# Five orders of work moved in a one-core decoder layer: key loads, gate loads, merge steps, x1 and the epsilon rows

**Profiler page.** One profiled execution on the slowest core, in us unless ns is written; L12 is line 12 of the kernel. 1 busy time (PEld: TensorE's weight loads), 2 busy tenths in 40 slices (PEclk: granted clock), 3 DMA queues, 4 the chain that ended last, 5 costly groups with the idle time before them and its releaser, 6 DMA issues.

```text
span 3026.2 us, 45940 instructions
## 1 busy us (share of the span) xinstructions
PE 2894.3 (96%) x17461; PEld 2681.6 (89%) x17461; DVE 1384.2 (46%) x2423; ACT 801.3 (26%) x1948; POOL 803.1 (27%) x546
## 2 busy tenths in 40 slices
PE   7999999999999999999999996779999999999997
PEld 5989998899899889898989984339999999999997
DVE  5475556545564654122232325668643333333334
ACT  5442144224313430232322333212420000000004
POOL 3332233223332232321211200023032322322322
PEclk9999999999999999999999997889999999999999
DMA  5534334343424352111312228695011111111111
GB/s 176 170 108 158 102 113 153 99 135 112 159 69 153 102 171 95 45 43 43 87 50 80 57 61 232 200 287 197 22 56 42 42 49 42 42 49 42 42 53 64
DMA packets 334101, 302.46 MB, mean 100 GB/s; under 512 B 26320, under 2 KB 302336, under 8 KB 332328
## 3 DMA queue, kind: packets, MB, share of 16 engines
q1 hardware_dynamic: 249464, 243.09, 26.2%
q10 hardware_dynamic: 84456, 56.93, 6.3%
HBM read 250.81 MB, written 102.91 MB: 117 GB/s over the span
## 4 chain that ended last, share of the span: by engine, by line
PE 88%; DVE 3%; DMA 3%; issue 2%; ACT 2%; POOL 1%; ACTq 1%; SPq 0%; DVEq 0%; POOLq 0%
PE ps L2127 24%; PE ps L2129 23%; PE ps L2128 23%; PE ps L2388 2%; PE ps L2272 2%; PE ps L2409 2%; PE ps L2330 1%; PE ps L2493 1%; PE ps L2327 1%; PE ps L2400 1%; PE ps L2279 1%; PE ps L2278 1%; PE ps L2477 1%; DMA wraw<-in_w_out_dram 1%; PE ps L2534 1%
## 5 line engine op out<-in xcount | busy, mean ns | idle before, releaser
L2127 PE MATMUL ps<-hH,wH 128*128 128x368 f32 (+1 forms) x2208 | 743.5, 337 | 7.5 <-ACT ssdc L924 2.2
L2129 PE MATMUL ps<-hH,wL 128*128 128x368 f32 (+1 forms) x2208 | 724.6, 328 | 0.0
L2128 PE MATMUL ps<-hL,wH 128*128 128x368 f32 (+1 forms) x2208 | 724.4, 328 | 0.0
L759 POOL CAST wH<-wraw 128x1024 fp32r<-128x1024 f32 (+1 forms) x178 | 199.2, 1119 | 1618.7 <-PE ps L2129 1292.7
L2127 PEld LDWEIGHTS ps<-hH,wH 128*128 128x128 f32 x2208 | 416.7, 189 | 45.8 <-issue 36.3
L761 POOL TENSOR_TENSOR wL<-wraw,wH 128x1024 fp32r<-128x1024 f32 (+1 forms) x178 | 440.7, 2476 | 14.3
L2128 PEld LDWEIGHTS ps<-hL,wH 128*128 128x128 f32 x2208 | 417.1, 189 | 0.5
L2129 PEld LDWEIGHTS ps<-hH,wL 128*128 128x128 f32 x2208 | 416.4, 189 | 0.0
L2127 PE MATMUL ps<-mH,wH 128*128 128x368 f32 (+1 forms) x1128 | 371.2, 329 | 0.0
L2128 PE MATMUL ps<-mL,wH 128*128 128x368 f32 (+1 forms) x1128 | 370.1, 328 | 0.0
L2129 PE MATMUL ps<-mH,wL 128*128 128x368 f32 (+1 forms) x1128 | 370.0, 328 | 0.0
(11 more groups left out here) (394 smaller groups left out, 4613.6 us busy)
## 6 DMA issues: line engine op xcount, KB each, us to landing
wraw<-in_w_in_dram SPq DMA_DIRECT2D x92, 512.0 KB, 4.2
wraw<-in_w_up_dram SPq DMA_DIRECT2D x44, 512.0 KB, 3.8
ssdcr<-cum_scr ACTq DMA_DIRECT2D x32, 512.0 KB, 5.3
out_dram<-in_cache_kv_w_dram SPq DMA_DIRECT2D x16, 960.0 KB, 5.4
smkraw<-in_cache_kv_w_dram SPq DMA_DIRECT2D x45, 256.0 KB, 6.9
wraw<-in_w_down_dram SPq DMA_DIRECT2D x22, 512.0 KB, 3.6
smkraw<-in_cache_kv_w_dram SPq DMA_DIRECT2D x9, 1024.0 KB, 6.2
smvraw<-in_cache_kv_w_dram SPq DMA_DIRECT2D x35, 256.0 KB
```

The source lines that it names most:

```text
L759: pool.tensor_copy(hi, a).then_inc(w_hi, 1)
L2127: pe.matmul(dst, hi, cols(mH[:, k, :], c), start=k == 0, stop=False)
L2128: pe.matmul(dst, hi, cols(mL[:, k, :], c), start=False, stop=False)
L2129: last = pe.matmul(dst, lo, cols(mH[:, k, :], c), start=False, stop=k == kt - 1)
```

**Timings so far.**

- median of 3 executions: 3032.77 us (3027.97 to 3044.05)
- the profiled execution: time, span: 3027.97 us, 3026.2 us
- TensorE busy: 2894.3 us (96%)
- VectorE busy: 1384.2 us (46%)
- ScalarE busy: 801.3 us (27%)
- GpSimd busy: 803.1 us (27%)
- moved by DMA: 302.46 MB, mean 100 GB/s
- chain that ended last: PE 88%, DVE 3%, DMA 3%, issue 2%, ACT 2%

**Computes.**

```python
def layer(x, kv_past, conv_prev, ssm_prev, p):
    h = rmsnorm(x, p['pre_mix_norm'])
    u = h @ p['w_in']
    qkv, z, xbc, dt_raw, gate_raw = split_in(u)
    for gi, (window, dil) in enumerate(ATTN_GROUPS):      # (128,1), (512,4), (2048,16)
        q, k, v = qkv[gi]
        ...                                               # prompt: dilated_attn_prompt; sampled: dilated_attn_sample over cache + new rows
    a_out = merge_dilation_groups(outs, lses)             # weights: softmax over the three groups' log-denominators
    ...                                                   # y: conv, chunked state-space scan, gated norm
    a_proj = a_out @ p['w_attn_out']
    b_proj = y @ p['w_ssd_out']
    gate_a = jax.nn.sigmoid(gate_raw[..., :D_MODEL])
    gate_b = jax.nn.sigmoid(gate_raw[..., D_MODEL:])
    mixed = (gate_a * a_proj + gate_b * b_proj) @ p['w_out']
    x = x + rmsnorm(mixed, p['post_mix_norm'])
    h2 = rmsnorm(x, p['pre_ffn_norm'])
    gu = h2 @ p['w_up']
    f = (jax.nn.silu(gu[..., :D_FF]) * gu[..., D_FF:]) @ p['w_down']
    x = x + rmsnorm(f, p['post_ffn_norm'])
    return x, new_kv, new_conv, ssm_out
```

**Change tried.** Five orders of work change; no instruction's size does. SyncE stores and loads: the sampled stage's new-key rows and the second sequence's keys go ahead of the two `atok` loads and the last unit's store; `gate_b`'s first chunk is loaded in rounds 0 and 1 of the loop (four rows each) and `gate_a`'s in rounds 2 to 5 (two rows each), where both were loaded in rounds 2 to 5; `x1` is loaded behind block 3 of `w_out` instead of block 5. In the merge of the last head pair, ScalarE takes the exponential behind `rows_in(1)`, and VectorE all steps behind `weigh(1)`. The token sums for the epsilon rows (nine small matmuls on TensorE and four small operations on VectorE) move from the end of the feed-forward loop to its beginning.

```diff
--- before.py
+++ after.py
@@ -598,16 +598,16 @@
                     sp.dma_start(maskS[:, :], mk_scr.unsqueeze(0).to_broadcast([HEADS, DS, 1176])).then_inc(mS_in, 16)
                     load_v(0)
                     send_unit(NJ - 1, 1)
+                    sp.wait_ge(kvn_out, 16 * 2)
+                    for b in range(DB):
+                        sp.dma_start(newS[:, b, :], n_scr[DS * b:DS * b + DS, :, b, :].rearrange("q h n -> h q n")).then_inc(mS_in, 16)
+                    sp.wait_ge(k_fill, 8)
+                    sp.wait_ge(k2_done, 1)
+                    load_k(1)
                     sp.wait_ge(a_out, 16 * 2)
                     for j in range(2):
                         sp.dma_start(atok[:, :, j * P:(j + 1) * P], a_scr[j]).then_inc(at_in, 16)
-                    sp.wait_ge(kvn_out, 16 * 2)
-                    for b in range(DB):
-                        sp.dma_start(newS[:, b, :], n_scr[DS * b:DS * b + DS, :, b, :].rearrange("q h n -> h q n")).then_inc(mS_in, 16)
                     send_unit(NJ - 1, 2)
-                    sp.wait_ge(k_fill, 8)
-                    sp.wait_ge(k2_done, 1)
-                    load_k(1)
                     sp.wait_ge(kvn_out, 16 * 8)
                     load_new(0)
                     merge_load(NJ - 1)
@@ -638,10 +638,8 @@
                         load_new(b + 1)
                         if b == 2:
                             sp.wait_ge(mg, MG * NJ)
-                        if b >= 2:
-                            for k in range(2):
-                                for m in range(2 * b - 4, 2 * b - 2):
-                                    load_gate(k, m)
+                        for m in range(4 * b, 4 * b + 4) if b < 2 else range(2 * b - 4, 2 * b - 2):
+                            load_gate(1 if b < 2 else 0, m)
                     for n in range(2, KD // 2):
                         load_proj(n)
                     sp.wait_ge(k_fill, 8 * DB)
@@ -658,7 +656,7 @@
                     load_gates(2)
                     for m in range(KD):
                         load(C_OUT + m, wou[:, :, m * P:(m + 1) * P], KD, P, C_OUT + m)
-                        if m == 5:
+                        if m == 3:
                             sp.wait_ge(g_ready[2], U_PROJ + KD)
                             sp.dma_start(x1[:, :, :], xt_scr).then_inc(xt_in, 16)
                     continue
@@ -1276,11 +1274,11 @@
             act.wait_ge(kvn_out, 16 * 8)
             expo(0)
             for b in range(2):
-                if b == 1:
-                    merge_exp(3)
                 keys_in(b + 1)
                 probs_in(b)
                 rows_in(b)
+                if b == 1:
+                    merge_exp(3)
                 expo(b + 1)
             for i in range(NT):
                 act.wait_ge(mt_ready, i + 1)
@@ -1879,13 +1877,11 @@
             dve.wait_ge(mS_in, 16 * (DB + 1))
             softmax(0)
             for b in range(2):
-                if b == 1:
-                    merge_ops(3, 1, 8)
                 own_keys(b + 1)
                 probs_in(b)
                 weigh(b)
                 if b == 1:
-                    merge_ops(3, 9, 13)
+                    merge_ops(3, 1, 13)
                 softmax(b + 1)
                 out_in(b)
             for i in range(NT):
@@ -2061,6 +2057,7 @@
                         dve.tensor_tensor(cols(m2[:, m, :], c), cols(m2[:, m, :], c), gff(c, m + 1), ALU.add).then_inc(g_free[c], 1)
 
             hidden(0, 0, U_FF)
+            eps_rows()
             dve.wait_ge(facc_zero, 1)
             with dve.Fori(0, 5) as i:
                 hidden(i * 2 + 1, 1, i * 24 + (U_FF + 4))
@@ -2087,7 +2084,6 @@
                 dve.wait_ge(job_act, JOBS.index(("x", t)) + 1)
                 dve.tensor_tensor(yt[0:r, t, :], yt[0:r, t, :], yprod[t % 3][0:r, :], ALU.add).then_inc(yt_dve, 1)
 
-            eps_rows()
             after = {12: 0, 14: 1, 20: 2, 22: 3}
             for n, (c, m) in enumerate(LAST):
                 dve.wait_ge(g_ready[c], U_LAST + m + 1)
@@ -2634,6 +2630,11 @@
             pe.wait_ge(w_split, C_FF + 5)
             for c in range(3):
                 up_part(3, c)
+            pe.wait_ge(rsF_ready, 3)
+            for t in range(NT + 1):
+                r = P if t < NT else NS
+                mm = pe.matmul(A[4][0:r, t:t + 1], rsF[:, t * P:t * P + r], ident[:, 0:1], start=True, stop=True)
+            mm.then_inc(fsum_ready, 1)
 
 
             def up(n, u, n0):
@@ -2667,8 +2668,6 @@
                 if k == 0:
                     for c in range(3):
                         pe.wait_ge(g_free[c], U_LAST)
-                if k == 1:
-                    pe.wait_ge(rsF_ready, 4)
                 if k >= 2:
                     if done[k - 2][0] == "f":
                         pe.wait_ge(fprod_done, done[k - 2][1] + 1)
@@ -2688,11 +2687,6 @@
                         mm = pe.transpose(banks[f // 4][0:r, (f % 4) * P:(f % 4 + 1) * P], src[:, f, t * P:t * P + r], ident[:, :])
                 mm.then_inc(job_ready, 1)
 
-            pe.wait_ge(rsF_ready, 3)
-            for t in range(NT + 1):
-                r = P if t < NT else NS
-                mm = pe.matmul(A[4][0:r, t:t + 1], rsF[:, t * P:t * P + r], ident[:, 0:1], start=True, stop=True)
-            mm.then_inc(fsum_ready, 1)
             pe.wait_ge(uL_ready, (FT // 2 - 1) * 2 + 4)
             pe.wait_ge(w_split, C_FF + 64 + 2)
             for n, (c, m) in enumerate(LAST):
```

**Forecast.** The prediction took TensorE, busy for 96% of the span, to bound the kernel. Its terms, -2 + 0.5 + 3 - 1, were summed to about 0, giving 3031 us in a range of 3020 to 3041 us.

**After the run.** Run time went up by 0.51%.

| | before | after |
|---|---|---|
| median | 3033.05 us (3027.97 to 3044.05) | 3049.64 us (3044.62 to 3055.33) |
| profiled execution: time, span | 3027.97 us, 3026.2 us | 3057.78 us, 3055.9 us |
| first changed stage to the end | 1200.6 us | 1216.5 us |

The ratio is 1.0051, 95% interval 1.0042 to 1.0060: the change makes the kernel about 16 us slower. So only the last line of the table, worked out from the starts of the same matmul in both traces, is read as the change: +15.9 us.

The account below looks back on a forecast made before the run.

Parts of the forecast that it names:

- SyncE's order: Ahead of the sampled attention: second batch's keys move before the atok loads and the last unit's store; -2 us.
- The epsilon rows: Around the feed-forward loop: they only move, and their cost is the same at either place; 0 us.
- x1 (the residual's load): Output projection: w_out block 4 waits behind x1, some 5 us instead of 2 us at block 6; +3 us.
- The way in which the prediction saw the kernel becoming slower: Later w_out blocks miss their slots in turn behind x1, each costing about 4 us, ending near 3050 us; slower 0.05.
- The merge: Last head pair: 3.4 us wait at ScalarE goes, 3.6 us wait for atok lengthens; net 0 to +1 us.
- The gate loads: Loop with the gate loads: spreading them over more rounds gives perhaps -1 us, since the engines set that loop.
- nearly all of TensorE's idle time between 1815 and 2060 us: Where sampled attention runs beside the merge: holds nearly all of the span in which TensorE is not busy.

**Why the prediction was wrong.**

The prediction was no change, 3031 us with a range of 3020 to 3041 us; the kernel went from 3033.05 to 3049.64 us, ratio 1.0051 (1.0042 to 1.0060). The loss is the sum of three separate costs. Undoing one of them at a time brought the ratio to 1.0029 (SyncE's order ahead of the sampled attention's loop), 1.0032 (x1) and 1.0031 (the epsilon rows); undoing all three brought it to 0.9998 (0.9989 to 1.0007).

- **The epsilon rows: the step that failed first.** The prediction held that nine small matmuls and four small operations cost the same at either end of the feed-forward loop, and put the move at 0 us. The small matmuls themselves do take 2.2 us in both traces. But the instructions in front of the loop shift its code, and at the new place TensorE's branch back took 3.5 us instead of 0.2 us, while instructions were loaded again (35 packets in rounds 2 to 5 where before had none). TensorE idled 0.6 to 1.0 us at each round with no engine to wait for, and four rounds lost 4.0 us in all. That the place of the code does it is shown both ways: 36 idle instructions put ahead of the loop of the kernel before, with no work moved, made the branch take 3.6 us and the kernel 3039.37 us against 3032.13 us; 220 more in the kernel after, a shift of 256 in all, brought the branch back to 0.2 us and the rounds to 143.1 us. The Trainium skill's page "Advanced Engine Details and Errata" (Sequencer and Instruction Queues, ISA Cache) gives TensorE 128 KB of instructions in lines of 16 KB, 256 instructions each. By that page the loop's round, 1768 records in the trace, is an estimated 6.9 lines, which touch seven lines or eight, by where in a line the loop starts. The trace agrees on the size of a line (36 packets more, 0.59 MB); how many lines stay resident no run here shows, as only shifts of 36 and 256 instructions were tried.
- **Behind the loop** the small matmuls were also missed: they had covered VectorE's last additions, and TensorE now waits 0.7 us there, also with the loop's code shifted by 256. In the trace, moving them away saved 1.0 us there where they cost 2.0 us in front of the loop.
- **SyncE's order: the sign was wrong.** The prediction followed only the keys of the second sequence: they could not be issued sooner, and with less ahead of them in the queue the gain was to be 2 us. TensorE's wait for them was 8.1 to 9.3 us in four kernels with the new order, against 8.5 us in two with the old order and the old merge, and 10.5 and 12.7 us in two with the old order and the new merge: no gain against the kernel before, 2 to 4 us with the rest alike. What was not followed is where the things that it overtook went. The last unit's store now stands behind those keys, and the merge's load, which needs the store to have landed, stands between the store and the keys of the third sequence. The third sequence's keys were issued 16 us later in the trace, at a place where everything ran 12 us later, and TensorE waited 8.9 us for them, 8.1 to 8.9 us in each kernel with the new order and not at all with the old one. With the order put back alone the kernel took 3042.42 us, some 7 us less; the stretch of the trace from the first sequence's key transposes to those of atok (the merge's result) took 71.9 us against 76.3.
- **x1 (the residual's load): the mechanism was right, the size partly by luck.** The prediction let block 4 of `w_out` wait behind x1, a stall of 5 us for one of 2 us, +3 us. The stall was 3.5 us: the prediction had TensorE want block 4 near 2109 us of the kernel before, and that kernel's trace starts it at 2112.43. The rest of the cost came from the granted clock, at its lower level for 6.8 us behind the stall against 3.4 us before, and the stage took 2.8 us more (157.7 against 154.9 us; 156.3 to 157.7 in the four kernels with x1 moved). With x1 behind block 5 again the kernel took 3043.39 us, 6 us less with an interval of 4 us to each side, so the timed cost may be larger than the traced one. The way in which the prediction saw the kernel becoming slower, one late block after another up to 3050 us, did not happen: there was one such wait, and that the kernel landed near 3050 us has other causes.
- **The merge: the two waits were named, the second was under-sized.** ScalarE's copies no longer made TensorE wait 3.4 us, and the wait for atok grew from 3.6 to 7.6 us, where the forecast was 0 to 1 us net. With merge and gate loads as the only changes the kernel took 3033.77 us, within some 3 us of before. In the traces with SyncE's old order the stretch up to atok's transposes took 71.1 and 71.9 us with the new merge and 68.4 and 68.0 us with the old one.
- **The gate loads: not isolated.** The prediction gave them a gain of 1 us. They were only run together with the merge's steps. The loop that has them took 118.3 to 122.1 us in five kernels with the new order of gate loads and 124.4 in a sixth, and 124.4 and 124.6 us in two with the old one. The granted clock was 0.88 to 0.90 in the five and 0.86 to 0.87 in the other three; whether the gate loads move it no run shows.
- **Two readings were off without deciding the outcome.** The prediction put nearly all of TensorE's idle time between 1815 and 2060 us; 62 of 132 us lie there, so the loss in the feed-forward loop, where TensorE had not idled, was out of its sight. And its terms sum to +0.5 us, which makes 3033 us from the median of 3032.77 us, and not 3031.

The traces put the sum together: from the first changed stage to the end 1200.6 us before and 1216.5 us after. The sampled attention has 3.5 us of it (7.9 us more up to atok's transposes, 4.4 us less in the loop behind them, at a granted clock of 0.88 against 0.86), the two projections 2.8 us, and the feed-forward with all behind it 8.9 us (824.3 to 833.2); the other 0.6 us lie at the start. The 8.9 us are 1.0 us for the small matmuls, 4.0 us at the loop's rounds, 1.6 us by a drop of the granted clock in its first round, whose cause is open, and 2.3 us in the last 33 us of the span. Those 2.3 us are not shown to come from the change: the last 45.6 us ran at a granted clock of 0.84 against 0.93 before, and the kernel with the epsilon rows put back had 0.84 there too.

**What to carry to other kernels.**

When a transfer is moved ahead in an in-order queue, follow the ones that it overtakes to their own readers, above all where one of them waits for another to land. A long loop can have a good and a bad place in the code: after putting an instruction ahead of it, look at its branch back, at the instruction packets and at the length of its rounds, since the loss shows up as "issue" in a loop that nobody touched. Work that only moves is costed at both places, also for what it used to cover at the old one. A loss of half a per cent shows better in a stage-by-stage comparison of the same matmul's starts than in two spans, which here differed by 13.9 us ahead of the change.

**What the runs showed of the hardware that was not expected.**

- The feed-forward loop's branch back on TensorE took 0.21 us where no instruction packets came in its rounds and 3.3 to 3.8 us where they did; 36 instructions decided which. Two earlier loops of this kernel pay it in all eight traces: their branches back took 3.3 to 5.6 us, before and after the change. The Trainium skill's "Advanced Engine Details and Errata" (Sequencer and Instruction Queues, Control Flow Timing) puts a compare-and-branch at about 108 ns; here it was 76 to 83 ns in the last round and the times above in the others, so the measurements decide.
- The gap of 0.6 to 1.0 us per round was smaller than the 3.5 us branch, as TensorE went on with matmuls while the branch ran: one branch began at 2414.1 us in the trace after, TensorE's matmuls went on to 2417.2, and the next began at 2417.9. A round lost 0.8 to 1.3 us.
- The first issue of one store on SyncE took 4.97 us when 3.6 MB of key and atok loads had just been issued ahead of it, and 4.9 to 5.2 us in all four kernels with that order. In the four with the old order the same issue took 0.55 to 0.56 us.
